# Three of four retention heads advance their state every 128 rows instead of every 256

## The chip, the core and the metric

The kernel runs on one core of a Trainium2 chip. The metric is the device time of one launch in microseconds (us). TensorE (PE) multiplies 128x128 tiles and writes PSUM banks of 128x512 fp32; VectorE (DVE), ScalarE (ACT) and GpSimd (POOL) work on vectors; SyncE (SP) issues the DMAs.

## The reference, cut to what matters

One layer of a hybrid decoder trunk over a prompt of 2048 rows of width 1024, and 8 x 4 sample rows. The part that is touched is the prompt's retention in chunkwise form, 4 heads, key width 256, value width 512:

```python
def retention_chunk(q, k, v, s, log_gamma):
    C = q.shape[2]
    ...
    scores = jnp.einsum('bhid,bhjd->bhij', q, k) * decay[None]
    inner = jnp.einsum('bhij,bhjv->bhiv', scores, v)
    cross = jnp.einsum('bhid,bhdv->bhiv', q_dec, s)
    s_new = jnp.exp(log_gamma * C)[None, :, None, None] * s + jnp.einsum('bhjd,bhjv->bhdv', k_dec, v)
    return inner + cross, s_new
```

The result does not depend on the chunk length C: a longer chunk has more inner products, a shorter one more state updates. After it come a normalisation of each row over the 512 values of a head, a gate, and the projection w_branch_ret (2048 to 1024), summed over the heads. A pooling branch, gates, the output projection and a final norm follow.

## The kernel before

The kernel has two stages. The first (up to about 1695 us of the profile) projects the input; it writes q, k, v and gates to DRAM. The second, the one that is touched, takes the prompt in NB = 4 blocks of T = 512 rows; here they are called block 1 to 4. In a block the heads 0 to 3 come one after another, and then the pooling branch, the output projection and a quarter of the sample work. hb = 4 b + h counts all heads. A block takes 287.2 us.

Everything is fp32 precision made of three fp32r products (high x high, high x low, low x high), `split_product`, L1317 to L1321; so every operand has to be split into a high part by ScalarE (a copy with rounding) and a low part by VectorE (a subtraction), and one product of the text is three matmuls with 512 columns.

A head works with chunks of CHUNK = 256 rows, c = 0 and 1, each made of two tiles of 128 rows:

- `scores(hb)`: keys times queries, 24 matmuls of 256 columns into banks 6 and 7. VectorE masks them (`mask_scores`), the two engines split them.
- `update(hb, c)`: keys transposed times values into banks 6 and 7, 12 matmuls. VectorE adds the result to the decayed state (`new_state`), two instructions. Banks 6 and 7 are one pair, so each update waits until `new_state` has read the one before it (semaphore `st_new`).
- `output(hb, c)`: two tiles of output in two banks. A tile has 6 matmuls against the split state (`st_hi`, `st_lo`; absent where the state is still zero, in chunk 0 of block 1), and 3 for its first tile or 6 for its second against the masked scores, because the second tile of a chunk also looks back at the first. That is 21 matmuls a chunk, or 9 for chunk 0 in block 1.
- `state_high` (ACT) and `state_low` (DVE) split the state. There is one pair of buffers `st_hi`, `st_lo`, so the next split waits until the outputs that read the last one are done.
- `statistics` (DVE), a power on POOL (`inv_std`), `output_bias` (DVE) and `normalize` (ACT) turn the two banks of a chunk into the normalised `og`; `normed` counts its tiles.
- `turn_og(hb - 1)`: 16 transposes of the normalised output of the head in front (line L1506). It waits for all four of that head's `normed`. VectorE then gates it (`gate_og`, z_in at L2448), both engines split it, and `branch(hb - 1, p)`, p = 0 and 1, multiplies it with w_branch_ret: four units of 12 matmuls each for a p. Its output banks 2 to 5 are read by `add_y`.
- The units' weights come by DMA into `raw` (4 slots), are split into `w_hi` and `w_lo` (6 slots) by `high` and `low`, five units ahead.

The order on every engine is written out by hand, and every engine takes its instructions strictly in that order (TensorE may load weights ahead). For a head of h > 0 TensorE has: update 0, output 0, turn_og of the head in front, update 1, branch p = 0, output 1, scores of the next head, branch p = 1. So a head's own turn_og lies in the next head. Head 0 has neither turn_og nor branch in it, only update 0, output 0, update 1, output 1, scores.

## Time and profile before

| | us |
|---|---|
| median of 3 runs | 2872.18 (2869.8 to 2874.38) |
| the profiled execution, its own time | 2872.6 |
| its span | 2870.8 |
| TensorE busy | 2809.0 (98%) |
| VectorE busy | 1816.5 (63%) |
| ScalarE busy | 1125.3 (39%) |

The profile is of one execution. Its own time is 0.4 us above the median, and 1.8 us lie outside its span. A "busy" matmul overlaps the next one: a matmul of 512 columns is shown with 0.39 us, but the next begins 0.233 us after it, so intervals are read from starts. A row of the timeline gives start, duration, engine, line, operation, output and inputs, and in brackets how long the engine had been idle before it and what ended that.

### The profile page before, as it was taken

The page shows a single profiled execution, that of the slowest core. Times are in us where ns is not written, and L with a number is a line of the kernel's source. Part 1 is how long each engine was busy: PE and PEld are TensorE (multiplying, and loading weights), DVE is VectorE, ACT ScalarE, POOL GpSimd, SP SyncE. Part 2 cuts the span into 40 slices and gives each one's busy share as a digit, 9 for nine tenths or more (in the row PEclk, how much of TensorE's full clock was granted, in tenths as well). Part 3 has the DMA queues.
Part 4 walks back from the last instruction along what each step waited for, and adds up shares of the span by engine and source line. Part 5 has one row for each costly group of instructions (what it writes and reads, how often), then busy time and mean ns, then how long its engine had stood idle before and what let it go on. Part 6 is the DMA issues. An engine that isn't in the chain of part 4 may idle for free.

```text
span 2870.8 us, 36713 instructions
## 1 busy us (share of the span) xinstructions
PE 2809.0 (98%) x13504; PEld 2256.0 (79%) x13504; DVE 1816.5 (63%) x2588; ACT 1125.3 (39%) x1901; POOL 677.9 (24%) x454
## 2 busy tenths in 40 slices
PE   6999999999999999999999999999999999999998
PEld 5888888888877777777777777877887788778875
DVE  7657666667554365555666656775677567756765
ACT  5444444444554443443434433333333333333332
POOL 5253443435332233434344320000000000000000
PEclk9999999999999999999999999999999999999999
DMA  4544444444564344453544456477447744884496
GB/s 142 191 147 152 171 147 154 161 170 155 169 230 138 116 147 165 156 182 123 184 138 154 159 233 246 170 278 310 184 168 278 312 184 169 278 312 185 168 333 242
DMA packets 281880, 552.80 MB, mean 193 GB/s; under 512 B 24216, under 2 KB 166936, under 8 KB 270559
## 3 DMA queue, kind: packets, MB, share of 16 engines
q1 hardware_dynamic: 281447, 550.18, 53.8%
q8 instruction: 110, 1.80, 0.3%
q14 instruction: 67, 0.55, 0.1%
q0 software_dynamic: 160, 0.19, 0.0%
q10 hardware_dynamic: 96, 0.07, 0.0%
HBM read 375.59 MB, written 175.14 MB: 192 GB/s over the span
## 4 chain that ended last, share of the span: by engine, by line
PE 88%; DVE 5%; issue 3%; DMA 3%; ACT 1%; POOL 1%; SPq 0%; ACTq 0%; DVEq 0%; POOLq 0%
PE bank L1319 28%; PE bank L1321 27%; PE bank L1320 27%; PE bank L1369 1%; PE bank L1392 1%; PE bank L1506 1%; DVE wa_lo L2165 1%; DMA raw<-in_w_branch_ret 1%; DMA s_in<-in_state_ret 1%; DVE w_lo L2165 1%; DVE xa_lo L2165 0%; PE bank L1622 0%; PE bank L1612 0%; PE bank L1314 0%; DVE xs L2179 0%
## 5 line engine op out<-in xcount | busy, mean ns | idle before, releaser
L1319 PE MATMUL bank<-xa_hi,wa_hi 128*128 128x512 f32 x2240 | 889.5, 397 | 3.8 <-ACT part_s L1860 3.1
L1320 PE MATMUL bank<-xa_lo,wa_hi 128*128 128x512 f32 x2240 | 874.1, 390 | 0.0
L1321 PE MATMUL bank<-xa_hi,wa_lo 128*128 128x512 f32 x2240 | 874.1, 390 | 0.0
L1319 PEld LDWEIGHTS bank<-xa_hi,wa_hi 128*128 128x128 f32 x2240 | 421.1, 188 | 105.8 <-issue 21.5
L1321 PEld LDWEIGHTS bank<-xa_hi,wa_lo 128*128 128x128 f32 x2240 | 420.8, 188 | 90.1
L1320 PEld LDWEIGHTS bank<-xa_lo,wa_hi 128*128 128x128 f32 x2240 | 421.4, 188 | 82.8
L2165 DVE TENSOR_TENSOR wa_lo<-w_raw,wa_hi 128x512 fp32r<-128x512 f32 x320 | 310.9, 973 | 189.8 <-ACT wa_hi L1853 188.7
L2165 DVE TENSOR_TENSOR wa_lo<-w_sum,wa_hi 128x512 fp32r<-128x512 f32 x240 | 194.0, 808 | 275.6 <-ACT wa_hi L1853 275.6
L2165 DVE TENSOR_TENSOR w_lo<-raw,w_hi 128x512 fp32r<-128x512 f32 (+1 forms) x288 | 182.1, 662 | 199.0 <-ACT w_hi L1967 199.0
L1853 ACT ACTIVATE wa_hi<-w_raw 128x512 fp32r<-128x512 f32 x320 | 200.9, 628 | 245.3 <-PE bank L1321 241.8
L1967 ACT ACTIVATE w_hi<-raw 128x512 fp32r<-128x512 f32 (+1 forms) x288 | 166.6, 603 | 317.3 <-PE bank L1321 225.2
L1221 POOL TENSOR_TENSOR w_sum<-w_raw,w_sum 128x512 f32<-128x512 f32 x80 | 128.0, 1600 | 414.6 <-DVE wa_lo L2165 412.7
L1319 PE MATMUL bank<-og_hi,w_hi 128*128 128x512 f32 x512 | 204.3, 399 | 1.4 <-DVE y L2460 1.1
L1320 PE MATMUL bank<-z_lo,w_hi 128*128 128x512 f32 x512 | 202.8, 396 | 0.0
L1321 PE MATMUL bank<-og_hi,w_lo 128*128 128x512 f32 x512 | 201.8, 394 | 0.0
L1853 ACT ACTIVATE wa_hi<-w_sum 128x512 fp32r<-128x512 f32 x240 | 150.3, 627 | 122.1 <-PE bank L1321 113.3
L1278 POOL TENSOR_TENSOR inv_std<-var_eps,half 128x2 f32<-128x2 f32 x32 | 25.7, 803 | 657.0 <-DVE var_eps L2434 657.0
L1229 POOL TENSOR_TENSOR w_sum<-w_raw,w_sum 128x512 f32<-128x512 f32 x80 | 105.7, 1322 | 293.3 <-DVE wa_lo L2165 293.3
L1235 POOL TENSOR_TENSOR c_out<-c_out,tmp 128x1024 f32<-128x1024 f32 x48 | 117.9, 2460 | 201.2 <-ACT tmp L1897 200.6
L2165 DVE TENSOR_TENSOR c_out<-bank,part_s 128x512 f32<-128x512 f32 x144 | 98.9, 687 | 92.4 <-PE bank L1321 69.9
L1216 POOL TENSOR_TENSOR w_sum<-w_raw 128x512 f32<-128x512 f32 x80 | 123.9, 1548 | 72.8 <-DVE wa_lo L2165 64.7
L1225 POOL TENSOR_TENSOR w_raw<-w_raw 128x512 f32<-128x512 f32 x80 | 132.6, 1657 | 0.0
(252 smaller groups left out, 4338.6 us busy)
## 6 DMA issues: line engine op xcount, KB each, us to landing
w_raw<-in_w_in SPq DMA_DIRECT2D x80, 1024.0 KB, 5.3
v_d<-turned SPq DMA_DIRECT2D x64, 512.0 KB, 3.2
qk_s<-qk_d SPq DMA_DIRECT2D x32, 1024.0 KB, 7.9
v_s<-v_d SPq DMA_DIRECT2D x32, 1024.0 KB, 11.2
raw<-in_w_branch_ret SPq DMA_DIRECT2D x128, 256.0 KB, 4.5
tabs<-in_c_rope SPq DMA_DIRECT2D x16, 1024.0 KB, 6.9
qk_d<-high SPq DMA_DIRECT2D x32, 512.0 KB, 4.4
qk_d<-c_low SPq DMA_DIRECT2D x32, 512.0 KB, 5.2
```

The source lines that it names most:

```text
L1216: pool.tensor_tensor(w_sum[:, 0], b12, b11, ALU.subtract).then_inc(w_summed, 1)
L1221: pool.tensor_tensor(w_sum[:, 1], b22, w_sum[:, 0], ALU.subtract).then_inc(w_summed, 1)
L1225: pool.tensor_tensor(b12, b22, b12, ALU.subtract).then_inc(w_summed, 1)
L1229: pool.tensor_tensor(w_sum[:, 1], b21, w_sum[:, 1], ALU.subtract).then_inc(w_summed, 1)
L1235: pool.tensor_tensor(c_out[:, j % 2, t], c_out[:, j % 2, t], tmp[t][:], ALU.mult).then_inc(z_mul, 1)
L1319: pe.matmul(out, lh, rh, start=first, stop=False, skip_group_check=onto)
L1320: pe.matmul(out, lh, rl, start=False, stop=False, skip_group_check=onto)
L1321: return pe.matmul(out, ll, rh, start=False, stop=last, skip_group_check=onto)
L1369: mm = pe.transpose(banks[6 + q % 2][:, (2 * i + e) * P:(2 * i + e + 1) * P], c_out[:, j % 2, t, e, tile * P:(tile + 1) * P], ident[:])
L1853: act.activation(wa_hi[:, n % SLOTS], src, ACT.Copy).then_inc(wa_hi_done, 1)
L1967: act.activation(w_hi[:, u % RING, 0:width], raw[:, u % RAW, 0:width], ACT.Copy).then_inc(w_hi_done, 1)
L2165: return dve.tensor_tensor(out, a, b_, op).then_inc(s, 1)
```

## The change

Heads 1 to 3 take chunks of 128 rows; head 0 keeps 256. The tables for rope and decay are built for a head's own chunk (`chunk(h)`). A head of h > 0 now has four updates of 6 matmuls (`short_update`) and four outputs of one tile (`short_output`), 9 matmuls each: 6 against the state and 3 against its own 128 x 128 scores. Tile 0 of block 1 has no state, and 3 matmuls. `scores` is as before and still computes 256 queries against each key tile. The state is split four times a head instead of twice. On TensorE the branch of p = 0 of the head in front is cut into two halves, and the four tiles stand around turn_og and these halves. On VectorE `state_low` for tile 1 now stands ahead of `gate_og`, and `statistics` of the first two tiles behind it.

TensorE's rows in the second block, where head 1 starts: v_s with kt_s is an update, st_hi, st_lo or sc with it an output, ident with og the transposes of head 0's output, og_hi with w_hi the branch. "..." stands for the rest of a group. Before:

```order
L1319 MATMUL bank<-v_s_106,kt_s_105 128x512 [waits sc_masked,tv_arrived10]
...
L1321 MATMUL bank<-v_s_106,kt_s_105 128x512
L1319 MATMUL bank<-st_hi,qk_s_104 128x512 [waits normed,sc_lo_done,st_lo_done]
...
L1321 MATMUL bank<-v_s_106,sc_lo 128x512
L1506 MATMUL bank<-ident,og 128x128 [waits normed,out_squared,y_added]
L1506 MATMUL bank<-ident,og 128x128 x15
L1319 MATMUL bank<-v_s_106,kt_s_105 128x512 [waits st_new,tv_arrived11]
...
L1321 MATMUL bank<-v_s_106,kt_s_105 128x512
L1319 MATMUL bank<-og_hi,w_hi 128x512 [waits w_lo_done,og_lo_done,og_gated]
```

and now:

```order
L1327 MATMUL bank<-v_s_106,kt_s_105 128x512 [waits sc_masked,tv_arrived10]
...
L1329 MATMUL bank<-v_s_106,kt_s_105 128x512
L1327 MATMUL bank<-st_hi,qk_s_104 128x512 [waits normed,sc_lo_done,st_lo_done]
...
L1329 MATMUL bank<-v_s_106,sc_lo 128x512
L1547 MATMUL bank<-ident,og 128x128 [waits normed,out_squared,y_added]
L1547 MATMUL bank<-ident,og 128x128 x15
L1327 MATMUL bank<-v_s_106,kt_s_105 128x512 [waits st_new]
...
L1329 MATMUL bank<-v_s_106,kt_s_105 128x512
L1327 MATMUL bank<-st_hi,qk_s_104 128x512 [waits normed,sc_lo_done,st_lo_done]
...
L1329 MATMUL bank<-v_s_106,sc_lo 128x512
L1327 MATMUL bank<-og_hi,w_hi 128x512 [waits w_lo_done,og_lo_done,og_gated]
```

Before, 12 + 21 matmuls stood ahead of the transposes and 12 between them and the branch. Now 6 + 9 stand ahead of them and 6 + 9 behind. The instruction that waits for `normed` (head 0's normalised output) has moved up by 18 matmuls. In the whole program TensorE has 12009 rows where it had 12063, 54 fewer.

VectorE's rows at the same place, from the state's first update on. Before:

```order
L2416 SCALAR_TENSOR_TENSOR state<-state,bank 128x512 [waits st_lo_done,st_hi_done,up_mm]
L2416 SCALAR_TENSOR_TENSOR state<-state,bank 128x512 [waits up_mm]
L2429 BN_STATS stats<-bank 128x6 [waits o_mm] x2
L2432 BN_AGGR mean_var<-stats 128x2 [waits bn_done] x2
L2434 TENSOR_SCALAR var_eps<-mean_var 128x2 [waits bn_done]
L2448 SCALAR_TENSOR_TENSOR z_in_102<-bank,ret_g,z_in_102 128x512 [waits ogt_mm,z_arrived0]
L2448 SCALAR_TENSOR_TENSOR z_in_102<-bank,ret_g,z_in_102 128x512 [waits ogt_mm] x3
L2165 TENSOR_TENSOR z_lo_103<-z_in_102,og_hi 128x512 [waits og_hi_done] x4
L2440 SCALAR_TENSOR_TENSOR norm_bias<-mean_var,inv_std 128x2 [waits o_pow]
L2165 TENSOR_TENSOR st_lo<-state,st_hi 128x1024 [waits st_hi_done]
L2416 SCALAR_TENSOR_TENSOR state<-state,bank 128x512 [waits st_new,st_lo_done,st_hi_done,up_mm]
L2416 SCALAR_TENSOR_TENSOR state<-state,bank 128x512 [waits up_mm]
```

and now:

```order
L2468 SCALAR_TENSOR_TENSOR state<-state,bank 128x512 [waits st_lo_done,st_hi_done,up_mm]
L2468 SCALAR_TENSOR_TENSOR state<-state,bank 128x512 [waits up_mm]
L2217 TENSOR_TENSOR st_lo<-state,st_hi 128x1024 [waits st_hi_done]
L2500 SCALAR_TENSOR_TENSOR z_in_102<-bank,ret_g,z_in_102 128x512 [waits ogt_mm,z_arrived0]
L2500 SCALAR_TENSOR_TENSOR z_in_102<-bank,ret_g,z_in_102 128x512 [waits ogt_mm] x3
L2217 TENSOR_TENSOR z_lo_103<-z_in_102,og_hi 128x512 [waits og_hi_done] x4
L2468 SCALAR_TENSOR_TENSOR state<-state,bank 128x512 [waits st_new,st_lo_done,st_hi_done,up_mm]
L2468 SCALAR_TENSOR_TENSOR state<-state,bank 128x512 [waits up_mm]
L2481 BN_STATS stats<-bank 128x6 [waits o_mm] x2
L2484 BN_AGGR mean_var<-stats 128x2 [waits bn_done] x2
L2486 TENSOR_SCALAR var_eps<-mean_var 128x2 [waits bn_done]
L2217 TENSOR_TENSOR st_lo<-state,st_hi 128x1024 [waits st_hi_done]
```

The split of the state (st_lo) has moved from behind the gating (z_in, z_lo) to ahead of it, and the statistics to behind it. A second st_lo has come in.

The diff, without the renumbering of semaphore counts:

```diff
@@ -121,6 +121,10 @@
     return 1.0 - 2.0 ** (-5.0 - np.arange(HEADS, dtype=np.float64))
 
 
+def chunk(h):
+    return P if h else CHUNK
+
+
 def shape_constants():
     inv = (np.float32(10000.0) ** (-np.arange(0, DK, 2, dtype=np.float32) / np.float32(DK))).astype(np.float32)
 
...
@@ -131,10 +135,9 @@
     cos, sin = angles(np.arange(SEQ))
     dcos, dsin = angles(PAST + np.arange(P) % ST)
     g = gammas()
-    local = np.arange(SEQ) % CHUNK
-
     rope = np.zeros((HEADS, 2, NS, P, 2, 2 * T), np.float32)
     for h in range(HEADS):
+        local = np.arange(SEQ) % chunk(h)
         for i, scale in enumerate((g[h] ** (local + 1.0), g[h] ** -(local + 1.0) * DK ** -0.5)):
             for c, t in enumerate((cos, sin)):
                 rope[h, i, :, :, c, :] = (t * scale[:, None]).T.reshape(P, NS, 2 * T).transpose(1, 0, 2)
...
@@ -694,9 +697,14 @@
 
             return 2 if hb % HEADS == 0 and c else 0
 
+        def updates(hb, c):
+
+            b, h = divmod(hb, HEADS)
+            return (NC + (HEADS - 1) * NT) * b + (NC + (h - 1) * NT if h else 0) + c
+
         def splits(hb, c):
 
-            return hb if hb < HEADS else HEADS + 2 * (hb - HEADS) + c
+            return updates(hb, c) - (min(hb, HEADS) if hb >= HEADS else hb + 1)
 
 
         @block.sync
...
@@ -1495,6 +1503,39 @@
                                            v_s[s][:, c, 1, j, :], not cross and j == 0, j == t)
                     mm.then_inc(o_mm, 1)
 
+            def short_update(hb, i):
+                s, c, j = hb % 2, i // 2, i % 2
+                if j == 0:
+                    pe.wait_ge(tv_arrived[s][c], 32 * (hb // 2 + 1))
+                if i:
+                    pe.wait_ge(st_new, 2 * updates(hb, i))
+                else:
+                    pe.wait_ge(sc_masked, 2 * hb + 2)
+                for d in range(2):
+                    w = slice(d * P, (d + 1) * P)
+                    split_product(banks[6 + d][:, :], kt_s[s][:, c, 0, j, w], kt_s[s][:, c, 1, j, w],
+                                  v_s[s][:, c, 0, j, :], v_s[s][:, c, 1, j, :], True, True).then_inc(up_mm, 1)
+
+            def short_output(hb, i):
+                s, c, j = hb % 2, i // 2, i % 2
+                cross = i or hb >= HEADS
+                if cross:
+                    pe.wait_ge(st_lo_done, splits(hb, i) + 1)
+                pe.wait_ge(sc_lo_done, 2 * hb + c + 1)
+                if i < 2 and hb % HEADS == 1:
+                    pe.wait_ge(normed, 4 * (hb - 1) + 2)
+                else:
+                    pe.wait_ge(normed, 4 * hb + max(i - 1, 0))
+                out = banks[j][:, :]
+                q = slice(i * P, (i + 1) * P)
+                if cross:
+                    for d in range(2):
+                        split_product(out, qk_s[s][:, 0, 0, d, q], qk_s[s][:, 0, 1, d, q],
+                                      st_hi[:, d, :], st_lo[:, d, :], d == 0, False)
+                k = slice(j * CHUNK + j * P, j * CHUNK + (j + 1) * P)
+                split_product(out, sc_hi[:, c, k], sc_lo[:, c, k], v_s[s][:, c, 0, j, :], v_s[s][:, c, 1, j, :],
+                              not cross, True).then_inc(o_mm, 1)
+
             def turn_og(hb):
                 if hb:
                     pe.wait_ge(y_added, KT * hb)
...
@@ -1738,14 +1779,23 @@
             for b in range(NB):
                 for h in range(HEADS):
                     hb = b * HEADS + h
-                    update(hb, 0)
-                    output(hb, 0)
                     if h:
+                        short_update(hb, 0)
+                        short_output(hb, 0)
                         turn_og(hb - 1)
-                    update(hb, 1)
-                    if h:
-                        branch(hb - 1, 0)
-                    output(hb, 1)
+                        short_update(hb, 1)
+                        short_output(hb, 1)
+                        branch(hb - 1, 0, range(2))
+                        short_update(hb, 2)
+                        short_output(hb, 2)
+                        branch(hb - 1, 0, range(2, 4))
+                        short_update(hb, 3)
+                        short_output(hb, 3)
+                    else:
+                        update(hb, 0)
+                        output(hb, 0)
+                        update(hb, 1)
+                        output(hb, 1)
                     if h + 1 < HEADS:
                         scores(hb + 1)
                     if h:
...
@@ -1973,15 +2023,14 @@
             def state_high(hb, c):
 
                 if c:
-                    act.wait_ge(st_new, 4 * hb + 2)
-
-                    if hb >= HEADS:
-                        act.wait_ge(o_mm, 4 * hb + 2)
+                    act.wait_ge(st_new, 2 * updates(hb, c))
+                    if c > 1 or hb >= HEADS:
+                        act.wait_ge(o_mm, 4 * hb + (c if hb % HEADS else 2))
                     elif hb:
                         act.wait_ge(o_mm, 4 * hb)
                 else:
                     act.wait_ge(o_mm, 4 * hb)
-                    act.wait_ge(st_new, 4 * (hb - HEADS) + 4)
+                    act.wait_ge(st_new, 2 * updates(hb - HEADS + 1, 0))
                 act.activation(st_hi[:], state[:, hb % HEADS], ACT.Copy).then_inc(st_hi_done, 1)
 
             def scores_high(hb, c):
...
@@ -2092,12 +2141,15 @@
                     state_high(hb, 1)
                     if h:
                         og_high(hb - 1)
+                        state_high(hb, 2)
                     normalize(hb, 0)
                     if hb == 1:
                         for u in range(RAW, LEAD):
                             high(u)
                     if h:
-                        highs(b, (h - 1) * UH, 4)
+                        highs(b, (h - 1) * UH, 2)
+                        state_high(hb, 3)
+                        highs(b, (h - 1) * UH + 2, 2)
                     if h + 1 < HEADS:
                         scores_high(hb + 1, 0)
                         scores_high(hb + 1, 1)
...
@@ -2404,17 +2456,17 @@
             def new_state(hb, c):
                 h = hb % HEADS
                 for d in range(2):
-                    dve.wait_ge(up_mm, 4 * hb + 2 * c + d + 1)
+                    dve.wait_ge(up_mm, 2 * updates(hb, c) + d + 1)
                     if hb < HEADS and c == 0:
                         dve.tensor_copy(state[:, h, d, :], banks[6 + d][:]).then_inc(st_new, 1)
                     else:
                         if d == 0:
                             dve.wait_ge(st_hi_done, splits(hb, c) + 1)
                             if c:
-                                dve.wait_ge(st_new, 4 * hb + 2)
+                                dve.wait_ge(st_new, 2 * updates(hb, c))
                             dve.wait_ge(st_lo_done, splits(hb, c) + 1)
                         dve.scalar_tensor_tensor(out=state[:, h, d, :], in0=state[:, h, d, :],
-                                                 scalar=float(gamma[h] ** CHUNK), in1=banks[6 + d][:],
+                                                 scalar=float(gamma[h] ** chunk(h)), in1=banks[6 + d][:],
                                                  op0=ALU.mult, op1=ALU.add).then_inc(st_new, 1)
 
             def state_low(hb, c):
...
@@ -2709,24 +2761,34 @@
                 for h in range(HEADS):
                     hb = b * HEADS + h
                     new_state(hb, 0)
-                    statistics(hb, 0)
                     if h:
+                        if hb == 1:
+                            dve.wait_ge(b_consts_in, 32)
+                        state_low(hb, 1)
                         gate_og(hb - 1)
-                    if b and h == 0:
-                        out_variance(b - 1)
-                    output_bias(hb, 0)
-                    if hb == 1:
-                        dve.wait_ge(b_consts_in, 32)
-                    state_low(hb, 1)
-                    new_state(hb, 1)
-                    if b and h == 0:
-                        final(b - 1)
-                    if hb == 1:
-                        for u in range(RAW, LEAD):
-                            low(u)
-                    if h:
-                        lows(b, (h - 1) * UH, 4)
-                        add_y(hb - 1, 0)
+                        new_state(hb, 1)
+                        statistics(hb, 0)
+                        state_low(hb, 2)
+                        output_bias(hb, 0)
+                        new_state(hb, 2)
+                        if hb == 1:
+                            for u in range(RAW, LEAD):
+                                low(u)
+                        lows(b, (h - 1) * UH, 2)
+                        state_low(hb, 3)
+                        lows(b, (h - 1) * UH + 2, 2)
+                        add_y(hb - 1, 0, range(2))
+                        new_state(hb, 3)
+                        add_y(hb - 1, 0, range(2, 4))
+                    else:
+                        statistics(hb, 0)
+                        if b:
+                            out_variance(b - 1)
+                        output_bias(hb, 0)
+                        state_low(hb, 1)
+                        new_state(hb, 1)
+                        if b:
+                            final(b - 1)
                     if h + 1 < HEADS:
                         mask_scores(hb + 1, 0)
                         mask_scores(hb + 1, 1)
```

## Rows read from the trace of the kernel before

**Rows 1.** the page: the span and TensorE's busy time
```profile
span 2870.8 us, 36713 instructions
...
PE 2809.0 (98%) x13504; PEld 2256.0 (79%) x13504; DVE 1816.5 (63%) x2588; ACT 1125.3 (39%) x1901; POOL 677.9 (24%) x454
```

**Rows 2.** the chain of waits (start, us, what), in the second block
```profile
2008.34 1.75 PE bank L1506 x16
...
2050.85 1.75 PE bank L1506 x16
```

**Rows 3.** timeline (start, us, what), TensorE, second block, start of head 1
```profile
2000.40 0.47 PE L1319 MATMUL bank<-v_s,kt_s 128*128 128x512 f32 x1 [0.88 <-DVE sc L2165]
...
2003.24 0.44 PE L1319 MATMUL bank<-st_hi,qk_s 128*128 128x512 f32 x1
...
2007.95 0.40 PE L1321 MATMUL bank<-v_s,sc_lo 128*128 128x512 f32 x1
...
2008.18 1.91 PE L1506 MATMUL bank<-ident,og 128*128 128x128 f32 x16
...
2012.85 0.47 PE L1319 MATMUL bank<-og_hi,w_hi 128*128 128x512 f32 x1
```

**Rows 4.** timeline, VectorE, the same stretch
```profile
2001.91 1.23 DVE L2165 TENSOR_TENSOR st_lo<-state,st_hi 128x1024 fp32r<-128x1024 f32 x1 [0.26 <-ACT st_hi L1985]
...
2003.05 1.29 DVE L2429 BATCH_NORM_STATS2 stats<-bank 128x6 f32<-128x512 f32 x2
...
2009.42 2.73 DVE L2448 SCALAR_TENSOR_TENSOR z_in<-bank,ret_g,z_in 128x512 f32<-128x512 f32 x4
```

**Rows 5.** timeline, ScalarE, the same stretch
```profile
2000.83 1.04 ACT L1985 ACTIVATE st_hi<-state 128x1024 fp32r<-128x1024 f32 x1
...
2005.77 1.45 ACT L1997 ACTIVATE og<-bank,norm_bias,inv_std 128x512 f32<-128x512 f32 x2 [3.89 <-DVE norm_bias L2440]
...
2008.44 1.06 ACT L1985 ACTIVATE st_hi<-state 128x1024 fp32r<-128x1024 f32 x1 [1.23 <-PE bank L1321]
```

**Rows 6.** timeline, TensorE, first block, heads 1 and 2
```profile
1720.62 1.97 PE L1506 MATMUL bank<-ident,og 128*128 128x128 f32 x16 [0.27 <-ACT og L1997]
...
1724.96 0.47 PE L1319 MATMUL bank<-v_s,kt_s 128*128 128x512 f32 x1 [2.38 <-DVE state L2409]
...
1729.79 0.47 PE L1319 MATMUL bank<-og_hi,w_hi 128*128 128x512 f32 x1 [0.25 <-issue]
...
1750.04 0.51 PE L1319 MATMUL bank<-og_hi,w_hi 128*128 128x512 f32 x1 [1.08 <-DVE y L2460]
...
1761.35 0.40 PE L1319 MATMUL bank<-v_s,kt_s 128*128 128x512 f32 x1
...
1770.88 0.47 PE L1319 MATMUL bank<-og_hi,w_hi 128*128 128x512 f32 x1
```

**Rows 7.** timeline, VectorE, first block, heads 1 and 2
```profile
1723.54 1.28 DVE L2409 COPY state<-bank 128x512 f32<-128x512 f32 x2
...
1726.36 2.73 DVE L2448 SCALAR_TENSOR_TENSOR z_in<-bank,ret_g,z_in 128x512 f32<-128x512 f32 x4
...
1746.25 1.35 DVE L2165 TENSOR_TENSOR w_lo<-raw,w_hi 128x512 fp32r<-128x512 f32 x2 [2.50 <-ACT w_hi L1967]
...
1760.08 2.48 DVE L2460 COPY y<-bank 128x512 f32<-128x512 f32 x4
```

**Rows 8.** timeline and DMA table (KB, us to landing): the constant final_g
```profile
1722.30 0.42 SPq L966 DMA_DIRECT2D final_g<-in_g_final  x1
...
final_g<-in_g_final SPq DMA_DIRECT2D x1, 512.0 KB, 5.1
```

**Rows 9.** by stretch: PE, PEld, DVE, ACT, POOL busy, clock, DMA, GB/s
```profile
1726.00:1730.00 4.00, 3.75 (x11) 2.68 (x10) 3.96 (x10) 2.52 (x4) 0.70 (x1) 0.63 0.91 365
...
2828.00:2832.00 4.00, 2.07 (x24) 1.11 (x23) 0.93 (x3) 0.82 (x2) 0.00 (x0) 0.94 1.01 398
...
2832.00:2836.00 4.00, 4.00 (x12) 3.18 (x13) 3.06 (x5) 0.63 (x1) 0.00 (x0) 0.64 0.47 186
```

18 lines of the change are left out of this document (9 added, 9 removed).

## The prediction

> **What bounds the kernel now.** I read the page first: TensorE is busy for 2809.0 us of a span of 2870.8 us [rows 1]. So time can come only from fewer matmuls or from gaps, and a new gap costs its full length. Next the chain of waits: through the heads it stays on TensorE, and from one transposing of a head's output to the next it takes 2050.85 - 2008.34 = 42.51 us [rows 2]. Then the timelines of TensorE, VectorE and ScalarE where head 1 begins, in the second block and in the first [rows 3 to 7]. The reader is to see there how closely the side engines already follow: in a head the branch begins 2012.85 - 2009.42 = 3.43 us after VectorE's first gating [rows 3, 4], and gating is the last thing it waits for.
>
> The profiled execution took 2872.6 us, 1.8 more than its span and 0.4 more than the median 2872.18. The sum is made against 2872.6.
>
> **What is removed.** From the first output matmul (2003.24) to the 21st (2007.95) there are 20 steps [rows 3], 0.235 us each; I use 0.233. In blocks 2 to 4 a head of h > 0 had 24 + 42 = 66 matmuls in updates and outputs and now has 24 + 36 = 60. The six removed give 1.40 us a head, 12.6 us in nine heads. In block 1 nothing is removed: 24 + 9 + 21 before, 24 + 3 + 27 now. That makes the 54 rows fewer.
>
> **What is moved, as one formula.** Ahead of the transposes stood 33 matmuls (21 in block 1), now 15 (9). Behind the beginning of the branch stood one output of 21, now two updates and two outputs, 30. So a head's length changes by the shift of its branch's beginning, counted from the head's first matmul, plus 9 x 0.233 = 2.10 us. What sets the branch's beginning is the whole question.
>
> **Heads 2 and 3, blocks 2 to 4.** Let T be the beginning of the transposes. Before, gating began at T + 1.24 and the branch at T + 4.67 [rows 3, 4]. Now `state_low` stands ahead of gating, and in these blocks its high half still waits for the first output: ScalarE begins it at T + 0.26 and takes 1.06 [rows 3, 5]; VectorE follows after 0.04 (2000.83 + 1.04 to 2001.91) and is free for the next instruction 1.14 later (2003.05 - 2001.91) [rows 4, 5]. Gating begins at T + 2.50 and the branch at T + 5.93. TensorE's own work until then, transposes 1.66, update 1.4, output 2.1 and a slow first step, ends at T + 5.2: a gap of 0.7 us. T itself comes 18 x 0.233 = 4.19 us earlier. Shift -4.19 + 1.26 = -2.93, head -2.93 + 2.10 = -0.83 us. The next thing that could be late is the third output's bank, read by the normalising of tile 0. From the beginning of gating: z_in and z_lo 5.0 (eight instructions at 0.63), new_state 1.2 [rows 7], statistics, power and bias 2.7 (2003.05 to 2005.77, [rows 4, 5]) and 0.3 for the part of a second `state_low` that the power doesn't cover, 0.8 for one tile and a handoff: 10.1. TensorE needs it after 3.43 + 30 x 0.233 = 10.4 us. It fits by 0.3. The other state splits have a half branch of 5.6 us and an update beside them. In head 3 no scores stand behind the last output, and the second half of `add_y` is now behind the last `new_state`; it ends about 0.2 us late. So -0.6 for head 3.
>
> **Head 1, blocks 2 to 4.** Its transposes need head 0's last two normalised tiles, and head 0 has no branch to hide that chain: mask, two splits, state split, statistics, power, bias, then ScalarE at 2005.77 for 1.45 us, so 2007.22 [rows 5]. All of it hangs on the scores and not on the work that is removed. Before, TensorE reached the transposes at 2008.18, 0.9 us late enough [rows 3]. Now it has its 6 + 9 matmuls done at about 2005.4 (the update from 2000.40 on, then the output still at 2003.24, because the state's split ends there, [rows 3, 4]) and stands until 2007.3. It gains 0.9 us where the moved work would give 4.2. Then `state_high` follows the normalising at 2007.1, `state_low` and so gating is ready at 2009.4, where it was before, and the branch begins at 2012.8 as before. Shift 0, head +2.1 us.
>
> Block sum: +2.05 - 0.83 - 0.63 = +0.6 us; three blocks +1.8 us.
>
> **Block 1.** Head 1: `state_low` and with it gating now wait for the constant final_g, issued at 1722.30 and 5.1 us on its way, so 1727.4 [rows 8]. Gating begins at 1728.5 instead of 1726.36 [rows 7], the branch at 1732.0 instead of 1729.79 [rows 6]: shift +2.2, with 2.1 for the moved work +4.3 us. Of this the wait of 1.08 us ahead of the second half of the branch goes [rows 6]: it came from weights that are split late (1746.25, [rows 7]), and TensorE arrives after that now. +3.2 us. If final_g landed at once, gating would still need the state's split, 2.3 us from 1723.54 + 1.28 on, so 1727.1: then +1.8; if the late weights came yet later, by the 2 to 3 us that their request moves back, up to +6. I take 3.2, as the landing is measured.
>
> Head 2: from its first matmul to the branch were 1770.88 - 1761.35 = 9.53 us [rows 6]. VectorE is free at 1762.56 (1760.08 + 2.48) and takes 1.28 for the new state [rows 7], ScalarE's split 1.06, `state_low` 1.14 until gating [rows 4, 5], with handoffs of 0.1 gating at 1766.2, the branch at 1769.6: 8.3 us. Shift -1.3, head +0.8. Head 3 the same with its 0.2: +1.0. Block 1: +5.0 us.
>
> **TensorE's clock.** In block 1 TensorE stood for 2.38 us ahead of head 1's second update [rows 6], and in the stretch from 1726 to 1730 the granted clock was 0.63, a mean between full speed (2.4 GHz) and its half (1.2 GHz) [rows 9]. That lay beside the wait for gating. Now TensorE stands ahead of the transposes too, for 0.27 + 12 x 0.233 = 3.1 us, as 12 fewer matmuls come before them [rows 6]. I add 0.5 us, between 0 (still hidden) and 1.5, the loss in such a stretch ((1 - 0.63) x 4 us, [rows 9]).
>
> Sum: 1.8 + 5.0 + 0.5 = +7.3 us, 2879.9 us.
>
> The extra instructions of VectorE (two pairs of `new_state`, two `state_low`, about 5 us a head of 42) and ScalarE (two splits, 2.1 us) are beside the branch; what they cost if they weren't is in the terms above, where they stand ahead of gating. SyncE's queue issues the same transfers. The requests for weights that wait for the low halves move back by some 5 us in a head, while they are needed more than 10 us later.
>
> **Rivals.**
>
> A, the clock falls in head 1 of every block. TensorE now stands for 0.9, 1.4 and 1.9 us within 8 us there, by the working above. For it: near the end a stretch with 1.9 us idle, 2828 to 2832, is followed by a granted clock of 0.64 in the next 4 us [rows 9]. Against it: waits of 0.88 at 2000.40 were followed by full-speed steps [rows 3]. Price: 1.5 us in each such stretch, as above, less 0 to 0.7 hidden by the wait for gating: 3 to 4.5 us in three blocks and 1 more in block 1, 2884 to 2885.5. By the Trainium skill (TensorE: Matmul & The Clock Gate, "HAM oscillation") the reduced clock is the default and only sustained activity keeps it away, so gaps that come back in each round of a loop are paid in each round; by that rule this rival is what happens. The trace agrees for the two places named.
>
> B, the other side: the six matmuls come out in full and no wait replaces them. Place: the transposes in head 1 and gating. It decides at the point where head 0's normalised tiles are ready 5 us after head 1's first matmul; the rows say 6.8 (2007.22 - 2000.40, [rows 3, 5]). It would give 2872.6 - 12.6 = 2860.0 us. That the chunks don't shrink at all is excluded by the 54 rows.
>
> C, no change: gating isn't what the branch waits for, as ScalarE's split of the state may find its inputs sooner or TensorE's own work takes to T + 5.9. Then 0.7 us a head is not lost, in six heads of blocks 2 to 4 and two of block 1: 2879.9 - 5.8 = 2874.1 us. Before, the wait at this place was only about 0.2 us, so the row that would prove the order of the two ends isn't there.
>
> D, in block 1 the late weights hold up the chain: +3 to 4 us, 2883 to 2884. For it: they were late already at 1746.25 [rows 7]; against it: the queue has time to drain.
>
> **How the numbers follow.** Forecast 0.53, 2877 to 2883; A 0.20; C 0.15; D 0.06; B 0.04; else 0.02. The predicted time is 2880. The range 2874 to 2887 takes in A and D and the upper half of C. From no change a measurement of this kernel can tell about 0.2%, 5.7 us: slower than 2877.9 are the forecast nearly whole, A and D, 0.76; within are C and the rest, 0.18; faster 0.06.
>
> **What would show it.** Right: in blocks 2 to 4 the transposes of head 1 wait about 1.9 us for ScalarE's og, their branch begins at the same distance from the block's start as before, heads 2 and 3 last about 41.7 us from transposes to transposes, and st_lo ends just ahead of gating in every head. In block 1 gating waits for final_g until about 1727.4. Wrong: heads 2 and 3 at 41.1 us (C), head 1 without a wait at the transposes (B), granted clocks under 1 at 2007 to 2014 and one and two blocks later (A), or a wait for raw that has grown (D).

## The result, and the profile after

| us | before | after |
|---|---|---|
| median of 7 runs each, on one chip | 2871.2 (2867.53 to 2874.38) | 2881.1 (2879.35 to 2882.51) |
| the profiled execution, its own time | 2872.6 | 2879.35 |
| its span | 2870.8 | 2877.6 |

The ratio is 1.0034 [1.0024, 1.0044]: 9.9 us slower, between 6.9 and 12.6. The forecast was 2880.0, 7.3 us more than before. Both lie inside the interval, but the heads show that one step of the forecast was wrong, and what it costs.

The page of the kernel after. It answers [rows 1]; the third line is GpSimd's power, a table row with busy time, mean ns, idle time before it and what ended that:

```profile
span 2877.6 us, 36797 instructions
...
PE 2799.4 (97%) x13450; PEld 2241.6 (78%) x13450; DVE 1874.4 (65%) x2660; ACT 1149.1 (40%) x1925; POOL 689.2 (24%) x454
...
L1286 POOL TENSOR_TENSOR inv_std<-var_eps,half 128x2 f32<-128x2 f32 x32 | 36.6, 1143 | 657.4 <-DVE var_eps L2486 657.4
```

54 matmuls fewer, 9.6 us less of TensorE's busy time, and yet 6.8 us more of span. So some 16 us of new gaps came. The same group of GpSimd stood in the page before with 25.7 us, 803 ns.

The groups by line and operation say where the gaps are, transposes and state outputs:

```profile
L1327 PE MATMUL bank<-st_hi,qk_s 128*128 128x512 f32 x118 | 48.8, 414 | 9.0 <-DVE st_lo L2217 7.5 <-ACT og L2046 0.2
...
L1547 PE MATMUL bank<-ident,og 128*128 128x128 f32 x256 | 30.7, 273 | 8.5 <-ACT og L2046 8.5
```

Before, the transposes had 0.3 us of idle time ahead of them, now 8.5, all of it for ScalarE's og (the normalised output). The outputs against the state have 9.0 where they had 2.3; 7.5 of it is for st_lo.

The chain of waits (start, us, what) at heads 1, 2 and 3 of the second block, answering [rows 2]:

```profile
2011.61 1.94 PE bank L1547 x16
...
2053.29 1.75 PE bank L1547 x16
...
2095.32 1.75 PE bank L1547 x16
```

From head 2's transposes to head 3's it is now 2095.32 - 2053.29 = 42.03 us; before it was 42.51 from one to the next. From head 1's to head 2's it is 41.68, but head 1's are the ones that come late.

TensorE's timeline in the second block where head 1 starts, answering [rows 3], and then the first block, answering [rows 6]:

```profile
2004.66 0.47 PE L1327 MATMUL bank<-v_s,kt_s 128*128 128x512 f32 x1 [0.88 <-DVE sc L2217]
...
2007.44 0.50 PE L1327 MATMUL bank<-st_hi,qk_s 128*128 128x512 f32 x1 [1.16 <-DVE st_lo L2217]
...
2011.61 1.94 PE L1547 MATMUL bank<-ident,og 128*128 128x128 f32 x16 [1.82 <-ACT og L2046]
...
2017.01 0.47 PE L1327 MATMUL bank<-og_hi,w_hi 128*128 128x512 f32 x1
...
2023.84 0.40 PE L1329 MATMUL bank<-v_s,kt_s 128*128 128x512 f32 x1
...
2024.37 0.47 PE L1327 MATMUL bank<-st_hi,qk_s 128*128 128x512 f32 x1
...
1719.17 1.97 PE L1547 MATMUL bank<-ident,og 128*128 128x128 f32 x16 [3.05 <-ACT og L2046]
...
1723.42 0.50 PE L1327 MATMUL bank<-v_s,kt_s 128*128 128x512 f32 x1 [2.28 <-DVE state L2461]
...
1726.90 0.80 PE L1327 MATMUL bank<-st_hi,qk_s 128*128 128x512 f32 x1 [1.68 <-DVE st_lo L2217]
...
1727.49 0.63 PE L1328 MATMUL bank<-st_lo,qk_s 128*128 128x512 f32 x1
...
1730.91 0.63 PE L1327 MATMUL bank<-og_hi,w_hi 128*128 128x512 f32 x1
```

In the second block TensorE stands for 0.88, 1.16 and 1.82 us. The first was there before. The 1.16 ahead of the first output and the 1.82 ahead of the transposes are new, and the branch begins 2017.01 - 2004.66 = 12.35 us into the head, where it was 12.45. The row of 2024.37 begins 0.53 us after the one before it instead of 0.233: that is the third output, and it waited 0.3 us. In the first block the transposes wait 3.05 us, the update 2.28, the output 1.68, and the slow steps of 0.43 us begin there.

VectorE, ScalarE and GpSimd, in the order of these engines, answering [rows 4, 5, 7]:

```profile
2021.36 0.17 DVE L2486 TENSOR_SCALAR var_eps<-mean_var 128x2 f32<-128x2 f32 x1
...
2021.44 1.22 DVE L2217 TENSOR_TENSOR st_lo<-state,st_hi 128x1024 fp32r<-128x1024 f32 x1
...
2023.24 0.16 DVE L2492 SCALAR_TENSOR_TENSOR norm_bias<-mean_var,inv_std 128x2 f32<-128x2 f32 x1 [0.59 <-POOL inv_std L1286]
...
2043.76 0.68 DVE L2217 TENSOR_TENSOR w_lo<-raw,w_hi 128x512 fp32r<-128x512 f32 x1
...
1725.62 1.23 DVE L2217 TENSOR_TENSOR st_lo<-state,st_hi 128x1024 fp32r<-128x1024 f32 x1 [2.26 <-DMA final_g<-in_g_final]
...
1726.77 2.72 DVE L2500 SCALAR_TENSOR_TENSOR z_in<-bank,ret_g,z_in 128x512 f32<-128x512 f32 x4
...
2010.02 1.45 ACT L2046 ACTIVATE og<-bank,norm_bias,inv_std 128x512 f32<-128x512 f32 x2 [3.89 <-DVE norm_bias L2492]
...
2023.44 1.45 ACT L2046 ACTIVATE og<-bank,norm_bias,inv_std 128x512 f32<-128x512 f32 x2 [2.44 <-DVE norm_bias L2492]
...
2021.61 1.60 POOL L1286 TENSOR_TENSOR inv_std<-var_eps,half 128x2 f32<-128x2 f32 x1 [11.82 <-DVE var_eps L2486]
...
2043.93 1.07 POOL L1286 TENSOR_TENSOR inv_std<-var_eps,half 128x2 f32<-128x2 f32 x1 [20.72 <-DVE var_eps L2486]
```

Read the power at 2021.61 (1.60 us) beside VectorE's st_lo (2021.44 to 2022.66), and norm_bias, which needs the power, at 2023.24. ScalarE's og for the third output's bank comes 0.2 later. In the kernel before, the same three steps of head 0 were:

```profile
2004.59 0.17 DVE L2434 TENSOR_SCALAR var_eps<-mean_var 128x2 f32<-128x2 f32 x1
...
2005.57 0.16 DVE L2440 SCALAR_TENSOR_TENSOR norm_bias<-mean_var,inv_std 128x2 f32<-128x2 f32 x1 [0.81 <-POOL inv_std L1278]
...
2004.84 0.70 POOL L1278 TENSOR_TENSOR inv_std<-var_eps,half 128x2 f32<-128x2 f32 x1 [13.75 <-DVE var_eps L2434]
```

From the start of var_eps to that of norm_bias it was 0.98 us there; here it is 1.88.

By stretch, the columns as in [rows 9]:

```profile
1725.00:1729.00 4.00, 2.32 (x6) 1.73 (x6) 3.38 (x5) 1.40 (x3) 0.00 (x0) 0.50 1.00 408
...
1729.00:1733.00 4.00, 4.00 (x13) 3.19 (x13) 4.00 (x7) 1.12 (x2) 0.00 (x0) 0.67 1.01 423
...
2004.00:2012.00 8.00, 4.37 (x19) 3.08 (x20) 6.02 (x12) 3.56 (x5) 0.70 (x1) 1.00 1.01 375
...
2012.00:2020.00 8.00, 8.00 (x43) 6.50 (x41) 7.56 (x12) 3.00 (x6) 0.00 (x0) 1.00 1.01 409
...
2296.00:2308.00 12.00, 9.86 (x49) 7.83 (x50) 9.93 (x19) 4.92 (x7) 0.70 (x1) 1.00 1.02 413
...
2586.00:2598.00 12.00, 10.18 (x52) 8.03 (x51) 9.93 (x19) 5.19 (x8) 0.70 (x1) 1.00 1.00 402
```

Of the heads, only head 1 of the first block saw the clock fall to its half level (1.2 GHz); it did so before the change as well (0.63 in [rows 9]). Near the end of the last block the granted clock falls in both kernels (0.64 in [rows 9], now 0.69 from 2836 to 2840).

The heads, from the first matmul of a head's first update to that of the next; all numbers are differences of starts of TensorE's rows. The lower three lines are the second block; the third and fourth lie within 0.04 us of it:

| us | before | after | change | forecast |
|---|---|---|---|---|
| block 1, head 1 | 46.11 | 49.65 | +3.54 | +3.2 and 0.5 for the clock |
| head 2 | 39.75 | 40.75 | +1.00 | +0.8 |
| head 3 and the rest | 199.30 | 200.47 | +1.17 | +1.0 |
| blocks 2 to 4, head 1 | 42.67 | 45.00 | +2.33 | +2.05 |
| head 2 | 42.49 | 42.03 | -0.46 | -0.83 |
| head 3 and the rest | 202.03 | 201.85 | -0.18 | -0.63 |

That is 5.7 us in block 1 and 1.7 in each of the others, 10.8 in all. The spans of the two executions differ by 6.8 only: the first stage was 1.45 us shorter in the one of after, and the end of the last block, behind head 3, 2.4 us.

Each kernel was profiled once more. In blocks 2 to 4 the heads came out within 0.04 us of the table, in block 1 within 0.5 (there head 3 and the rest of after took 200.98), with spans of 2873.7 and 2877.4. How much of the rest is chance can be read from all thirteen profiles of this case. The first stage ends anywhere from 1696.2 to 1699.5 us, in kernels of either chunk length. The end is different: from the first matmul of the last block's pooling branch (bank<-pl_hi) to the end of the span it is 169.4 to 172.2 us in the five profiles whose head 3 has 256 rows there, and 167.4 to 169.7 in the eight with 128 rows, 2.4 us less on average. So a good part of the shorter end probably belongs to the change. Its cause is not shown, and the forecast has no term for it.

### The profile page after: what moved, and what is told of

Its sections match the earlier page's. It is cut to its first block, busy times and chain, and to the rows that moved or that the text cites. A ratio compares the mean times of both kernels' runs of the same rounds, so it can differ in the third digit from the quotient of the medians.

```text
span 2877.6 us, 36797 instructions
## 1 busy us (share of the span) xinstructions
PE 2799.4 (97%) x13450; PEld 2241.6 (78%) x13450; DVE 1874.4 (65%) x2660; ACT 1149.1 (40%) x1925; POOL 689.2 (24%) x454
## 4 chain that ended last, share of the span: by engine, by line
PE 87%; DVE 6%; issue 3%; DMA 2%; ACT 1%; POOL 1%; SPq 0%; DVEq 0%; ACTq 0%; POOLq 0%
PE bank L1327 28%; PE bank L1329 27%; PE bank L1328 27%; PE bank L1377 1%; PE bank L1400 1%; PE bank L1547 1%; DVE wa_lo L2217 1%; DVE xs L2231 1%; DVE xa_lo L2217 1%; DVE w_lo L2217 1%; DMA s_in<-in_state_ret 0%; PE bank L1663 0%; PE bank L1653 0%; DVE c_out L2217 0%; PE bank L1675 0%
## 5 line engine op out<-in xcount | busy, mean ns | idle before, releaser
L1329 PE MATMUL bank<-og_hi,w_lo 128*128 128x512 f32 x512 | 201.8, 394 | 0.0
L1286 POOL TENSOR_TENSOR inv_std<-var_eps,half 128x2 f32<-128x2 f32 x32 | 36.6, 1143 | 657.4 <-DVE var_eps L2486 657.4
```

The costliest lines, as they stand in the source:

```text
L1286: pool.tensor_tensor(inv_std[:, w], var_eps[:, w], half[:, 0:2], ALU.pow).then_inc(o_pow, 1)
L1329: return pe.matmul(out, ll, rh, start=False, stop=last, skip_group_check=onto)
```

## The experiments

All kernels were timed beside the kernel before on the chip that they ran on, and ratios are to that. A head's length is read as in the table. In the variants of the kernel after, a helper `short(hb)` says which heads have chunks of 128 rows; the others keep the order of the kernel before. The helper is not shown below.

**The bias ahead of the second split.** The chain to the third output is statistics, power (GpSimd), bias, normalising. This kernel is the one after with GpSimd's result used before VectorE starts its next subtraction:

```diff
                         statistics(hb, 0)
-                        state_low(hb, 2)
                         output_bias(hb, 0)
+                        state_low(hb, 2)
                         new_state(hb, 2)
```

> The changed kernel, with VectorE's split of the state for tile 2 moved from ahead of the bias of tiles 0 and 1 to behind it. Theory (the port): in the changed kernel GpSimd's power lasts 1.60 us where it begins together with that split, against 0.70 to 1.07 us before, so the bias is late and the third output waits 0.3 us in each of 12 heads. Then the power is back at 0.7 to 1.1 us, the wait of 0.3 us in front of the third output is gone, and the kernel is about 3 us faster than the changed one, 2878 us or a ratio of 1.0023 to before. Rival (the power is slow for another reason, such as DMA traffic at that moment): it still lasts 1.6 us, the split then comes later, and the time is that of the changed kernel or up to 3 us more.

Measured 2875.63 us, ratio 1.0018 [1.0009, 1.0027]; after stood at 1.0034, so it takes back about 4.6 us, where about 3 were expected; the two intervals touch, but the heads below say the same, 4.7. Heads of blocks 2 to 4: 44.63, 41.67, 201.37; block 1: 49.33, 40.31, 200.18. VectorE and GpSimd here:

```profile
2062.07 0.17 DVE L2497 TENSOR_SCALAR var_eps<-mean_var 128x2 f32<-128x2 f32 x1
...
2063.05 0.16 DVE L2503 SCALAR_TENSOR_TENSOR norm_bias<-mean_var,inv_std 128x2 f32<-128x2 f32 x1 [0.81 <-POOL inv_std L1291]
...
2063.12 1.22 DVE L2228 TENSOR_TENSOR st_lo<-state,st_hi 128x1024 fp32r<-128x1024 f32 x1
...
2062.32 0.70 POOL L1291 TENSOR_TENSOR inv_std<-var_eps,half 128x2 f32<-128x2 f32 x1 [18.64 <-DVE var_eps L2497]
```

The power is back to 0.70 us, var_eps to norm_bias to 0.98, and head 2 is 42.49 - 41.67 = 0.82 shorter than before, which is the forecast's 0.83. 0.3 to 0.5 us in each of twelve heads came from the power beside the subtraction.

**Only heads 2 and 3.** Head 1 keeps its 256 rows, in all blocks (`chunk` is P for h >= 2).

> 128-row chunks for heads 2 and 3 only, in all four blocks; head 1 is as before the change. Theory (head 1 has the loss): head 1's first matmul to head 2's is back from 45.0 to 42.65 us in blocks 2 to 4 and from 49.65 to 46.1 us in block 1, so the kernel is 3 x 2.35 + 3.5 = 10.6 us faster than the changed one and equal to before within 1 us: heads 2 and 3 gain 0.65 us in each of three blocks and lose 2.2 us in block 1. Rival (the loss lies in VectorE's extra instructions in every head): heads 2 and 3 keep two thirds of the loss of 9.9 us, so the kernel is 6 to 7 us above before.

Measured 2869.7 us, ratio 0.9997 [0.9988, 1.0006]. Head 1 is 42.64 in blocks 2 to 4, and heads 2 and 3 are as in the kernel after (42.05, 201.8). In block 1, head 1 lasts 45.45 (46.11 before), although nothing in it was changed: over the eight profiles with its old order it lies between 45.45 and 46.49, so differences of some tenths in this one head mean nothing. The whole is not told apart from the kernel before. All that the change loses in blocks 2 to 4 is in head 1.

**Only heads 2 and 3, only in blocks 2 to 4** (P for h >= 2 and b > 0), where the forecast had a gain:

> 128-row chunks for heads 2 and 3 of blocks 2 to 4 only, otherwise the changed kernel's order, the bias still behind the split for tile 2. Theory: head 2 lasts 42.03 us against 42.51, head 3 gains about 0.2, so 2 us faster than before, ratio 0.9993, and 2 us slower than the run with the bias moved.

Measured 2867.0 us, ratio 0.9988 [0.9979, 0.9997], heads 42.03 and 201.8. By the table it is 3 x (0.46 + 0.18) = 1.9 us, by the clock 3.4 us with an interval from 0.9 to 6.0. The two agree within that interval; the shorter end of the last block would close the gap.

**Only head 1, blocks 2 to 4** (P for h = 1 and b > 0), 18 matmuls fewer:

> 128-row chunks for head 1 only, in blocks 2 to 4; everything else as before the change. It removes 18 matmuls, 4.2 us of TensorE's time. Theory (head 1's transposes wait for the normalised tiles of head 0): each of the three heads is 2.3 us longer, so the kernel is 7 us slower than before, ratio 1.0024; TensorE waits about 1.9 us for ScalarE's og in front of the transposes, and again for the split of the state in front of the first output. Rival (the loss in head 1 is only the first block's constant and weights, and the other blocks gain their matmuls): 4.2 us faster, ratio 0.9985.

Measured 2877.38 us, ratio 1.0024 [1.0014, 1.0035], +6.9 us; head 1 lasts 45.0 us, head 2 42.5 as before, head 3 and the rest 202.3 (202.03 before). Head 1 alone costs 2.33 us a block and takes work away.

**The constant's wait behind the gating.** In block 1 VectorE waits for final_g ahead of the split, though the constant is used only at the end of the block. Here the wait stands behind the gating:

```diff
                     if h:
-                        if hb == 1:
-                            dve.wait_ge(b_consts_in, 32)
                         state_low(hb, 1)
                         gate_og(hb - 1)
+                        if hb == 1:
+                            dve.wait_ge(b_consts_in, 32)
                         new_state(hb, 1)
```

> The changed kernel, with VectorE's wait for the constant final_g moved from ahead of the first split of the state in head 1 of block 1 to behind the gating. Theory (block 1's head 1 loses 1 us to this constant, as VectorE stood 2.26 us for it): the split and gating begin when ScalarE's high half is ready, about 1.1 us sooner, so the branch begins about 1 us sooner and the kernel is 1 us faster than the changed one. Rival (the half clock or the late weights set the end of this head, not the gating): no difference; head 1 of block 1 stays at 49.6 us from its first matmul to head 2's.

Measured 2878.66 us, ratio 1.0028 [1.0017, 1.0039]. VectorE and then TensorE in block 1:

```profile
1725.45 2.72 DVE L2511 SCALAR_TENSOR_TENSOR z_in<-bank,ret_g,z_in 128x512 f32<-128x512 f32 x4
...
1745.04 1.34 DVE L2228 TENSOR_TENSOR w_lo<-raw,w_hi 128x512 fp32r<-128x512 f32 x2 [1.95 <-ACT w_hi L2026]
...
1747.50 1.27 DVE L2479 SCALAR_TENSOR_TENSOR state<-state,bank 128x512 f32<-128x512 f32 x2
...
1748.92 0.36 PE L1332 MATMUL bank<-qk_s 128*128 128x256 f32 x1 [1.31 <-DVE state L2479]
```

Gating starts 1725.45 - 1713.62 = 11.83 us into the head, where it was 12.98 in the kernel after, and the branch 15.46 instead of 17.12. Yet the head is 49.46 long, only 0.19 shorter. The weights' low halves (w_lo at 1745.04) still come late; y and the new state queue behind them, and the scores wait 1.31 us for that state (1747.50). The prediction had +1.8 us for the head without the wait; it is +3.35 (49.46 - 46.11). Of the two expectations of this run the rival came true: no difference beyond the scatter of this head. Of the 1.66 us by which the branch starts earlier, 1.31 are lost again in the scores' wait behind the late weights.

**The order of bias and split in the kernel before.** Does the swap alone cost anything there? `state_low` goes ahead of `output_bias`, both behind the gating.

> The kernel before, with one pair of VectorE's instructions exchanged in heads 1 to 3: the split of the state now stands ahead of the bias of tiles 0 and 1, as in the changed kernel. One look, to measure the power by itself. In the kernel before, gating stands between the statistics and the bias, so the power starts beside gating's reads of PSUM and lasts 0.7 us. Theory (only a split or another SBUF-to-SBUF subtraction that begins beside it lengthens the power): it still lasts 0.7 us here, as the split comes 5 us after it, and the time is that of before. Rival (the power is lengthened wherever the split is near): over 1 us.

2871.62 us in one execution; heads 42.64, 42.52, 202.0 to 202.6, the power 0.70 us. There the power runs beside z_in, which reads one of its tensors from a bank, and is done long before the split.

**The split ahead of gating in the kernel before.** Only that, with chunks of 256 rows:

```diff
                     if h:
+                        if hb == 1:
+                            dve.wait_ge(b_consts_in, 32)
+                        state_low(hb, 1)
                         gate_og(hb - 1)
...
                     output_bias(hb, 0)
-                    if hb == 1:
-                        dve.wait_ge(b_consts_in, 32)
-                    state_low(hb, 1)
+                    if h == 0:
+                        state_low(hb, 1)
```

> The kernel before, 256-row chunks everywhere, with one thing of the change alone: in heads 1 to 3 VectorE's split of the state for chunk 1 stands ahead of the gating. Theory (the branch follows the gating, and the gating this split): in blocks 2 to 4 gating begins 2.5 us after the transposes instead of 1.24, the branch 5.9 us after them instead of 4.67, so each of nine heads is 1.2 us longer; block 1 has the split ready early and loses only in head 1: about 11 us slower, ratio 1.004. The power of those tiles begins beside this split and lasts 1.6 us instead of 0.7, at no cost here, as 9 us of branch are behind it. Rival (gating isn't what the branch waits for): no difference.

Measured 2885.37 us, ratio 1.0058 [1.0044, 1.0072], +16.6 us. From the transposes to the branch it is 5.91 us instead of 4.66 in blocks 2 to 4, and their three heads are 1.2, 1.2 and 1.3 to 1.6 longer: some 11 us, as expected. Block 1 gave 5.6 more where I had expected about 1. Head 1 has 3.4 of it: the split, and with it gating, now waits for final_g (gating 13.35 us into the head, before 11.12), and the branch begins 2.2 later; the other 1.2 were not traced, but the last weights' low halves come 0.9 later there. So in the kernel before, this one move costs head 1 of block 1 about as much as the whole change does (3.54). The other 2.2 are heads 2 and 3, where the branch begins 1.1 later, since the split stands behind the statistics as well. GpSimd and VectorE:

```profile
2060.37 1.73 POOL L1278 TENSOR_TENSOR inv_std<-var_eps,half 128x2 f32<-128x2 f32 x1 [13.67 <-DVE var_eps L2434]
...
2060.32 1.23 DVE L2165 TENSOR_TENSOR st_lo<-state,st_hi 128x1024 fp32r<-128x1024 f32 x1
```

A power beside the split again, 1.73 us long, in a kernel whose chunks were not touched. So the stretching belongs to the pair of instructions. The later branch accounts for the heads' 1.2 us, so the power cost nothing here that shows.

**Another order.** For heads 2 and 3 of blocks 2 to 4: gating first, the first output behind the transposes and the second update, and the four units of the branch spread out between the tiles. The diff shows TensorE's order. VectorE and ScalarE were reordered with it: gating ahead of the first split, the bias ahead of the split for tile 2, three of the four units' weights ahead of the statistics, and `add_y` in one piece at the end.

```diff
                         short_update(hb, 0)
-                        short_output(hb, 0)
                         turn_og(hb - 1)
                         short_update(hb, 1)
-                        short_output(hb, 1)
+                        short_output(hb, 0)
                         branch(hb - 1, 0, range(2))
+                        short_output(hb, 1)
                         short_update(hb, 2)
+                        branch(hb - 1, 0, range(2, 3))
                         short_output(hb, 2)
-                        branch(hb - 1, 0, range(2, 4))
                         short_update(hb, 3)
+                        branch(hb - 1, 0, range(3, 4))
                         short_output(hb, 3)
```

> 128-row chunks for heads 2 and 3 of blocks 2 to 4 only (36 matmuls fewer, 8.4 us), in another order: TensorE has update 0, transposes, update 1, output 0, two units of the branch, output 1, update 2, one unit, output 2, update 3, one unit, output 3. VectorE gates ahead of the first split of the state again, and statistics and bias stand ahead of the split for tile 2. Theory (what is left of the loss in heads 2 and 3 is the gating behind the state's split and the power's delay): no wait is left, a head lasts 41.0 us against 42.5 before and 42.0 in the changed kernel, and the kernel is 8 us faster than before, ratio 0.997. Rival (VectorE, 5 us more a head, is itself the limit): the waits come back at another place, output 2 or 3, and less than 4 us are gained.

Measured 2864.46 us, ratio 0.9977 [0.9968, 0.9986], -6.6 us. TensorE:

```profile
2046.05 1.97 PE L1552 MATMUL bank<-ident,og 128*128 128x128 f32 x16 [0.35 <-DVE y L2528]
...
2087.51 1.97 PE L1552 MATMUL bank<-ident,og 128*128 128x128 f32 x16 [0.35 <-DVE y L2233]
```

From transposes to transposes 87.51 - 46.05 = 41.46 us. The 0.35 us for y is new: the first output had covered the copies of the last branch (VectorE, 2043.51 to 2045.99), and now nothing does. That is most of the half microsecond between the expected 41.0 and 41.46.

**The order of after with the bias first, heads 2 and 3 of blocks 2 to 4.** The first and the third experiment together:

> 128-row chunks for heads 2 and 3 of blocks 2 to 4 only, in the changed kernel's order, with the bias ahead of the split for tile 2. Theory: 41.67 us for head 2 as in the run with the bias moved and about 0.6 us less for head 3, so 3 x 1.4 = 4 us faster than before, ratio 0.9985; the rest of the 8.4 us stays as the wait of 0.6 us for gating and its restart. Rival (the gating wait costs nothing, since another wait would stand there): 8 us faster.

Measured 2864.8 us, ratio 0.9977 [0.9968, 0.9986], -6.6 us where 4 were expected (the interval reaches from -4.0 to -9.2). Heads 41.59 to 41.66 and 201.4 to 201.75, that is 0.9 and 0.3 to 0.6 less, about 4 us in three blocks; the rest fits the shorter end of the last block. Of the three kernels that beat the kernel before, this one and the one with the other order are the fastest, by the same amount. The third is the same kernel with the bias behind the split (-3.4).

**Both kernels once more.**

> The kernel before, unchanged, profiled once more. In the profiles so far the time from the first pool-branch matmul of the last block to its output projection was 57.8 to 58.0 us in three kernels with 256-row chunks in heads 2 and 3, and 55.5 to 57.7 us in five with 128-row chunks there; in both the waits are for transfers of the sample's state. Theory (these transfers' landing varies by some us from execution to execution): it comes out anywhere from 55.5 to 58 us here. Rival (the change shifts these transfers and gets 2 us back): 57.8 to 58.0 us again.

> The changed kernel, profiled once more, for the same stretch. Theory (it varies): anywhere from 55.5 to 58 us. Rival (the change gets 2 us back there): 55.7 us again. Head 1 to head 2 is 45.0 us and head 2 to head 3 42.0 us again in either case.

2875.44 and 2879.23 us, one execution each; the heads and ends are used above. The stretch that the expectations name, from the pooling branch's projection (bank<-pg_hi) to the output projection (bank<-w_hi) in the last block, took 59.0 and 57.3 us here, where it had been 58.0 and 55.7. Over all kernels it ranges from 55.5 to 59.0, and a kernel with 256 rows, the one with the split ahead of gating, has 56.3. So this stretch alone varies and does not tell the chunks apart; the whole end, in the section on the result, does on average.

## Why the prediction came out as it did

- **The sign and the place.** Right. In blocks 2 to 4 eighteen fewer matmuls stand in front of the transposes, twelve fewer in block 1, and in head 1 the transposes now wait for ScalarE's og. In head 1 of blocks 2 to 4 a wait of 1.82 us (forecast 1.9) takes the gain, and the branch begins where it did.
- **Gating behind the split.** Right: the branch starts 5.91 us after the transposes (9.38 - 3.47), forecast 5.93, and the same step in the kernel before gives the same 5.91. Rival C, that nothing waits for gating, is excluded by both.
- **"It fits by 0.3".** This step failed. I let the power run beside VectorE's second st_lo at its usual 0.70 us and counted 0.3 for what of the subtraction it didn't cover. In fact the power ended only after the subtraction. var_eps to norm_bias was 1.88 us, not 1.28, so the chain was 10.7 us long, not 10.1, against the 10.4 that TensorE allows: late by 0.3, which is the 0.3 us wait of the third output. With the slow first step behind a wait it costs 0.3 to 0.5 us in each of twelve heads, 4.7 us by the heads of the first experiment. So head 2 took 42.03 us from transposes to transposes, not the 41.7 of the prediction. With it the forecast would have been 7.3 + 4.7 = 12.0, where the heads gave 10.8. The other 1.2 us are terms that I had too high: without the power (first experiment) block 1 gives +4.7 where I had 5.5, and the other blocks +0.48 each where I had 0.6.
- **The clock.** Rival A did not happen in blocks 2 to 4: the clock stayed 1.00 across gaps of 0.88, 1.16 and 1.82 us. In the Trainium skill's example (TensorE: Matmul & The Clock Gate, "HAM oscillation") the clock falls again in every round of a loop and is paid for in every round. That example has one long wait for a DMA a round, and the prediction took its rule over to three short waits; in these blocks they were not paid for. Nor did the rows that the prediction named both agree with the rule, as it says: after the 0.88 us at 2000.40 the steps were at full speed. Only block 1, with gaps of 3.05, 2.28 and 1.68 us, shows the fall, once. There ten steps, most of 0.43 us, cost 2.0 us, of which most lay beside the wait for gating: gating began at 1726.77, so the branch could have started at 1730.2 and did at 1730.91, 0.7 us where I had 0.5.
- **Block 1, head 1.** The size was close (+3.54 against 3.7, of it 0.3 from the power), the reason was half right. VectorE did wait for final_g, until 1725.62, where I had 1727.4 in a head that began 1.45 us later. But with that wait moved the head would be +3.35, not the +1.8 that I gave for it. The late weights of rival D are the bound just behind it. They did not add to it, so D's +3 to 4 us on top fell. As this head varies by up to 1 us without any change in it (45.45 to 46.49), the closeness of the size says little.
- **Block 1, heads 2 and 3.** +1.00 and +1.17 against +0.8 and +1.0, and +0.56 and +0.88 without the stretched power. So my working was 0.1 to 0.2 too high, and the power hid it.
- **Rival B** (faster, 2860) fell with the wait of 1.82 us.

So 2880 came as close as it did to the measured 2881.1 partly by luck. One step was missed by 4.7 us; 1.2 us of that came back in the other terms, and probably some 2 more in the end of the last block, for which the sum had no term. The interval of the measurement, 6.9 to 12.6, doesn't tell the sum without the stretched power (7.3) from the one with it (12.0). The heads do.

## What to carry to other kernels

Where a chain passes through GpSimd for a tiny instruction, put the next VectorE instruction with two SBUF operands behind the use of its result, not beside it: here that swap of two lines was worth 4.6 us, and it costs only where something waits for the chain (with 256 rows and the split ahead of gating it cost nothing that shows). Work taken from in front of a wait is worth nothing unless what is waited for comes earlier as well, so apply such a change only to the stages where it does (heads 2 and 3 of blocks 2 to 4: -3.4 us, and -6.6 with the swap; heads 1 to 3 of all blocks: +9.9 us, and +5.2 with the swap).

## What the runs showed of the hardware

GpSimd's power of 128x2 elements lasted 0.70 us alone or beside z_in. Beside a subtraction of two SBUF tensors it lasted longer the longer that was: 0.80 us beside a w_lo of 0.42 (128x256), 1.07 beside one of 0.68, 1.60 beside a st_lo of 1.22, and 1.73 beside a st_lo of 1.23 that began only 0.05 us ahead of it. In each of the four it ended 0.55 to 0.56 us after the subtraction: 2121.20 + 0.42 and 2121.37 + 0.80; 2043.76 + 0.68 and 2043.93 + 1.07; 2021.44 + 1.22 and 2021.61 + 1.60; 2060.32 + 1.23 and 2060.37 + 1.73. All twelve powers beside a st_lo in the kernel after lasted 1.60. So it looks held until the subtraction is done, and not slowed by a share. The Trainium skill (SBUF — State Buffer, "Who interferes with whom") says that VectorE with two inputs in SBUF takes the port that a GpSimd instruction reads by, and whichever issues first keeps it to its end. The four pairs agree with that, and z_in, which reads one of its two tensors from a bank, left the power at 0.70.

A short gap is not a clock loss by itself: 1.82 us of standing ahead of the transposes left the granted clock at 1.00 in all three blocks. Nor does its length decide alone: near the end of the last block a wait of 1.64 us (up to 2837.42) lies in a stretch, 2836 to 2840, with a granted clock of 0.69.
